# Two extra constant matmuls on TensorE after the scores of each attention unit

## What was changed

After the scores and the softmax of unit i have been put in the plan, a step `warm` is put there too. Only TensorE acts on it: it takes the next bank of the ring and multiplies the 128x128 identity with the first 256 columns of the constants, twice, into the same place. The first product's semaphore marks the bank as full, the second's as free again. Nothing reads the bank. The step has no cost in the plan, so the background work stands where it stood between the steps.

```diff
@@ -417,6 +417,7 @@ run_units
                         add_load(("bias", units[i]["bias"]), None)
                     emit(("score", l, s, kind, i), cost)
                     emit(("soft", l, s, kind, i))
+                    emit(("warm", l, s, kind, i))
                 if 1 <= i <= n:
                     emit(("scale", l, s, kind, i - 1))
                 if 2 <= i < n + 2:
@@ -820,6 +821,10 @@ TensorE's program
                         key = un["key"] + ("s", a)
                         bk = fill(key)
                         fills(nc.tensor.matmul(bk[:, 0:w], un["q"], kk, start=True, stop=True), key)
+                elif op == "warm":
+                    bk = fill(step)
+                    fills(nc.tensor.matmul(bk[:, 0:N], ident, consts[:, 0:N], start=True, stop=True), step)
+                    frees(nc.tensor.matmul(bk[:, 0:N], ident, consts[:, 0:N], start=True, stop=True), step)
                 elif op == "turn":
                     _, l, s, kind, i = step
                     un = units_of[(l, s, kind)][i]
```

## The computation

```python
def neighbourhood_attention(q, k, v, k_ctx, v_ctx, rpb):   # 8 heads of 64; each segment of 256 tokens
    s_loc = where(valid, q . k * scale + bias, NEG_INF)     # latent keys in a window, with a bias
    s_ctx = q . k_ctx * scale                               # 256 context keys
    p = softmax(concatenate([s_loc, s_ctx]))
    return p[..., :n_loc] @ v + p[..., n_loc:] @ v_ctx

def mla_attend(qn, qr, kn, kr, v):                          # 8 heads, query and key 64 + 32 wide
    p = softmax((qn . kn + qr . kr) * MLA_QK_DIM ** -0.5)
    return p @ v

def trunk_layer(...):
    a, m, s = neighbourhood attention, latent attention, spatial gating of h = modulate(rms_norm(x))
    x += mod * ((g_a * (a @ w_b0) + g_s * (s @ w_b1) + g_m * (m @ w_b2)) @ w_out)
    h2 = modulate(rms_norm(x))
    x += mod * peer_ffn(h2)

def peer_ffn(h, ...):
    idx, gate = top 16 experts of each head                 # product keys
    act = gelu(exp_u[idx] . h)
    return sum over heads and k of gate * act * exp_v[idx]
```

## The kernel as it stood

| | |
|---|---|
| time, median of 3 | 5470.74 us (5467.77 to 5484.56) |
| the profiled execution's own time | 5477.72 us |
| its span | 5475.9 us |
| TensorE matmul busy | 4325.7 us (79%), 19168 instructions |
| VectorE, ScalarE, GpSimd busy | 3042.9 us (56%), 1237.9 us (23%), 2781.0 us (51%) |
| mean granted clock of TensorE | 0.868 |
| HBM traffic | 301 GB/s over the span |
| chain that ended last | TensorE 44%, GpSimd 17%, VectorE 14%, DMA 13% |

### Its profile

The page is one execution under the profiler, slowest core; times in us unless marked ns, Lnnn a source line. Parts: engine busy times, 40 slices in busy tenths (PEclk is TensorE's granted clock), DMA queues, the critical chain, the costliest instruction groups (busy, mean ns, idle before and its releaser), DMA issues.

```text
span 5475.9 us, 57373 instructions
## 1 busy us (share of the span) xinstructions
PE 4325.7 (79%) x19168; PEld 2414.8 (44%) x19168; DVE 3042.9 (56%) x8176; ACT 1237.9 (23%) x3643; POOL 2781.0 (51%) x2566
## 2 busy tenths in 40 slices
PE   7989888888988878987855558999788799655555
PEld 4467643433675345653411115668534455211111
DVE  1211767886127876466666542531687655777643
ACT  1421122444212331122211113540233111111111
POOL 0000466777205755666677770000376566777776
PEclk9789898989998889998966688999888999877778
DMA  5544799999638988999999992114698899999999
GB/s 195 192 158 141 268 368 366 369 348 363 222 125 313 341 295 332 400 379 374 362 360 375 391 396 93 57 54 156 232 332 326 317 358 396 386 399 392 374 404 359
DMA packets 464130, 1651.73 MB, mean 302 GB/s; under 512 B 51168, under 2 KB 57440, under 8 KB 463840
## 3 DMA queue, kind: packets, MB, share of 16 engines
q0 software_dynamic: 368640, 1342.34, 64.6%
q1 hardware_dynamic: 95200, 305.73, 15.5%
HBM read 1645.77 MB, written 2.10 MB: 301 GB/s over the span
## 4 chain that ended last, share of the span: by engine, by line
PE 44%; POOL 17%; DVE 14%; DMA 13%; issue 7%; ACT 4%; SPq 0%; DVEq 0%; POOLq 0%; ACTq 0%; PEldq 0%
PE banks L654 16%; DMA vb<-in_peer_v_dram,idx 11%; PE banks L935 9%; POOL vb L1458 9%; POOL ub L1447 8%; DVE ub L1398 5%; PE banks L743 4%; PE banks L670 3%; PE banks L822 2%; PE banks L845 2%; PE banks L833 1%; PE banks L783 1%; DMA ub<-in_peer_u_dram,idx 1%; DMA wring<-w_gate_dram 1%; PE banks L907 1%
## 5 line engine op out<-in xcount | busy, mean ns | idle before, releaser
L1447 POOL DMA_INDIRECT ub<-in_peer_u_dram,idx x1280 | 1416.6, 1107 | 2116.7 <-DVE idx L1386 1336.1
L935 PE MATMUL banks<-vb,dg 128*64 128x512 f32 x5120 | 1574.2, 743 | 696.8 <-DMA vb<-in_peer_v_dram,idx 638.7
L1398 DVE CUSTOM_DVE_ANT_0 ub<-ub,h2cur 128x1024 f32<-128x1024 f32 x1280 | 1530.2, 1222 | 618.9 <-DMA ub<-in_peer_u_dram,idx 494.2
L1458 POOL DMA_INDIRECT vb<-in_peer_v_dram,idx x1280 | 1363.8, 1065 | 561.2 <-issue 340.5
L935 PEld LDWEIGHTS banks<-vb,dg 128*64 128x64 f32 x5120 | 405.1, 159 | 1608.3 <-issue 1356.4
L654 PE MATMUL banks<-region,wring 128*128 128x256 f32 x3840 | 884.3, 390 | 39.3 <-ACT region L999 25.3
L654 PEld LDWEIGHTS banks<-region,wring 128*128 128x128 f32 x3840 | 738.8, 195 | 220.3 <-issue 108.6
L1146 ACT ACTIVATE dg<-consts,wgt 128x64 f32<-128x64 f32 x1280 | 358.5, 338 | 851.8 <-PE banks L935 434.3
L654 PE MATMUL banks<-h2T,wring 128*128 128x256 f32 x1280 | 315.4, 404 | 21.4 <-ACT h2T L999 21.4
L1341 DVE SCALAR_TENSOR_TENSOR region<-region,banks 128x256 f32<-128x256 f32 x120 | 50.5, 421 | 487.6 <-PE banks L654 487.4
L743 PE MATMUL banks<-region,wring 128*128 128x256 f32 (+1 forms) x1056 | 260.2, 406 | 48.0 <-ACT region L999 48.0
(11 more groups left out here) (146 smaller groups left out, 3776.2 us busy)
## 6 DMA issues: line engine op xcount, KB each, us to landing
wring<-w_gate_dram SPq DMA_DIRECT2D x120, 512.0 KB, 4.5
wring<-w_mod_dram SPq DMA_DIRECT2D x96, 512.0 KB, 4.7
wring<-w_pq_dram SPq DMA_DIRECT2D x80, 512.0 KB, 5.8
wring<-w_branch_dram SPq DMA_DIRECT2D x60, 512.0 KB, 5.0
wring<-w_out_dram SPq DMA_DIRECT2D x40, 512.0 KB, 4.2
ub<-in_peer_u_dram,idx POOLq DMA_INDIRECT x1280, 6.6
vb<-in_peer_v_dram,idx POOLq DMA_INDIRECT x1280, 6.7
region<-in_na_rpb_dram SPq DMA_DIRECT2D x64, 256.0 KB, 3.2
```

The lines of the kernel that those rows point to most:

```text
L935: ins = nc.tensor.matmul(bank(ACC[a])[64 * g:64 * g + 64, :], dg[:, n % DG_RING, :], vb[:, n % V_RING, a * 512:(a + 1) * 512], start=first ...
L1398: nc.vector.tensor_tensor_reduce(out=ub[:, n % U_RING, :], in0=ub[:, n % U_RING, :], in1=h2cur[:, g, :], scale=1.0, scalar=0.0, op0=ALU.mu ...
L1447: pool.indirect_dma_start(ub[:, n % U_RING, :], None, u_rows, bass.IndirectOffsetOnAxis(ap=idx[:, u % IDX_RING, j:j + 1], axis=0)).then_in ...
L1458: pool.indirect_dma_start(vb[:, n % V_RING, :], None, v_rows, bass.IndirectOffsetOnAxis(ap=idx[:, u % IDX_RING, j:j + 1], axis=0)).then_in ...
```

## On the chip

New time over old: 1.0125, so slower.

The kernel got slower: 5539.03 us, the median of 7 runs (5530.51 to 5554.36), against 5471.74 us of the kernel before (now 8 runs); the ratio is 1.0125, 95% interval 1.0109 to 1.0140, which is 68 us (60 to 77). The profiled execution took 5541.25 us, its span is 5539.5 us, 63.6 us longer than the one of before.

What follows compares the result with a forecast made beforehand. TensorE was taken to bound the second layer's neighbourhood and following latent attention, the gathers 48 units beside them; 31 + 18 + 22 + 15 + 20 = 106 us more gave 5575 us, range 5530 to 5615.

Steps and rivals of the forecast that it cites:

- The forecast of 31 us: Second layer's neighbourhood attention: TensorE alone sets the time, a pair costs 0.99 us, so 32 units give 31 us.
- The 16 latent units that follow: Second layer's latent attention after the neighbourhood attention: 16 us of added columns plus 2 us waiting for a later unit's exponential.
- The context units: 32 units, 31 us of added work, TensorE clock only 0.75; denser work may raise it, so 22 us counted.
- The 48 units of the first layer: Units beside the expert gathers, 850 to 1369 us: gathers bound them, so 15 us counted of 47 us added.
- the 32 latent units of segment B: Last two latent stages, beside gathers: 32 us added, DMA at 0.87 and 0.90, TensorE idle 84 us; 20 us counted.
- The strongest rival: All attention stages: products lift the clock to full, more than paying their 157 us, giving about 5455 us; faster 0.05.
- The rival's own sum of 170 us: TensorE time lost to the clock over all profiled attention stages, some 170 us, about 37 us in the context units.

## Review

### Why the prediction was right, and its terms too large

The main cause of the slowdown lies in the 48 attention units of the second layer that run with no gathers (the expert layer's transfers) beside them. TensorE had next to no idle time there before (busy 105.00 of 105 us in the neighbourhood attention), and one unit followed the other every 3.74 us there and every 3.60 us in the latent attention. With the change they follow every 4.65 and 4.70 us. In the 32 neighbourhood units that is the products' plain time on TensorE, 29 us; in the 16 latent units it is a wait for a PSUM bank, 15 us, which runs beside the products and is the longer of the two. With the change made in these 48 units alone the kernel was slower by a ratio of 1.0064 (1.0043 to 1.0086), 35 us of the whole change's 68; with the change in the other 112 units it was 1.0037 (1.0014 to 1.0059), 20 us.

- The forecast of 31 us for the second layer's neighbourhood attention, a pair of products at 0.99 us fully on the path, was right in kind: the stage got 29 us longer, 32 units of 0.91 us each. The price taken from the scores (1.48 us for 768 columns) was 0.08 us too high.
- The 16 latent units that follow were put at 18 us: 16 for the columns and 2 for a wait for a bank. They gave 15, but the split was wrong, and it is luck that the sum came near. A unit of 768 keys has five jobs for the ring of five banks (two of scores, two of transposes, one of values), so each job met its own bank; with a sixth the value product takes the bank of scores that haven't been read. With the ring turned and no product made, these units already take 4.70 us, the same as with the products. With the products made and the ring untouched they take 4.46.
- That wait is strong by itself: with the ring turned and no product made the kernel was slower by 1.0093 (1.0068 to 1.0117), 51 us, since the neighbourhood units wait too (4.42 us a unit). With the products made into a bank that was going to be overwritten anyway, and the ring untouched, it was slower by 1.0138 (1.0113 to 1.0163), 76 us. Either half of the change costs most of it or all, because the products run in the very gap that the ring opens. So to keep the products and put back the ring alone gained 0.24 us in each of these latent units (4.70 to 4.46), nothing in the neighbourhood units (4.65 in both), and nothing in the kernel's time (the intervals of 68 and 76 us overlap).
- The context units were put at 22 us and gave about 7 by the two traces. This is where the profile of before misled: it shows 16 of them at a clock of 0.74 in 73.0 us, and a second profile of the same instructions showed 0.84 and 64.5 us. Against that one the context units cost about 14. So the term was too large against either.
- The 48 units of the first layer that were put at 15 us gave 14, and the 32 latent units of segment B, put at 20, gave 16. That they came so near is in part luck: in the execution where the same first layer ran ahead of an unchanged stage, they gave 6 and 8. The forecast's reason, that the gathers bound these stages, was only half the truth. What fits into TensorE's idle time is hidden and the rest isn't: in the first layer's neighbourhood attention the first pair cost 4 us and two further products in each unit 12 more.
- The terms add up to 81 us by stages, not 106. (By the forecast's own sum, 5575 us is 1.9% above the time before and not over 2%.) Of the two profiled executions the one with the change is 63.6 us longer, since a long stretch without attention took 18.8 us less. Most of that is scatter: it was 7.6 us less with nothing changed ahead of it, and 5.3 with the whole first layer changed; the other runs had 8.2 (ring alone), 6.7 (products alone) and 16.7 (four products). So the profile of before had this stretch slower than every other one. Whether the change gives back anything there stays open, for each of these is a single execution.
- The strongest rival was that a lifted clock pays for all of it. It is real but small. In the first layer's neighbourhood attention the clock went from 0.91 to 0.96, and TensorE was busy 16.6 us more for 27.5 us of products (32 times 0.86 us): an estimated 11 us of its time saved there. But in the steady second-layer stage it had been 1.00 already (3403.3 to 3507.0 us of the kernel before), and there was nothing to win. The rival's own sum of 170 us lost to the clock (busy time times one less the clock) is also too large: the five stretches that it names give 136. Over the thirteen stretches with attention units alone it is an estimated 95 us before and 60 after, and none of that was won in the second layer's three stretches without gathers (13 before, 14 after). Over the whole kernel the clock went from 0.868 to 0.883.

The Trainium skill, "TensorE: Matmul & The Clock Gate", section "What's actually happening", says that the throttled state is the default and that activity releases it. The trace agrees as far as it goes: beside the gathers and in the context units the denser work had the higher clock (0.96 against 0.91, 0.97 against 0.74 and 0.84). At the start of the second layer's neighbourhood attention it doesn't show: TensorE was busy 15.88 of the first 15.90 us, at a clock of 0.50. The same page, section "A second HAM failure mode: psum-queue depth-cycling", tells of a bf16 kernel in which stepping through the PSUM banks left small idle times between groups of matmuls, at which the clock fell and rose again. That isn't seen in this float32 kernel: with the ring turned and no products, TensorE was busy 77.50 of 90 us of the second layer's neighbourhood attention, with a wait in every unit, at a clock of 1.00.

### What to carry to other kernels

Before adding work to "warm" an engine, read the clock in the very stage, in steady state: where the engine is already busy all the time at full clock, as in the stage here that ran at 1.00, each product costs its whole length. Where the engine has idle time, added work hides in it up to the amount that there is, and a higher clock mostly gains time that wasn't on the path. An added job that takes a buffer from a ring has a second cost, apart from its own time: see which older job the next ones now wait for. Test the two apart, since they may hide in each other, as 51 and 76 us made 68 here. A part of the kernel that an experiment leaves unchanged is a free second look at the kernel before: use it before explaining a difference. The same instructions gave 37 us in one pair of profiles here and 20 in another.

### What the runs showed of the hardware

- A float32 product of 128x128 with 128x256 costs 0.86 us for a pair at full clock (the kernel with the products alone, in the second layer's latent units, clock 1.00: 3.60 to 4.46 us a unit), 0.43 us each. In the neighbourhood units the pair cost 0.91 (3.74 to 4.65 us a unit).
- The same instruction stream, 16 context units, ran at a granted clock of 0.74 and took 73.0 us in one execution, and 0.84 and 64.5 us in another, of kernels that are the same up to and far beyond that point. In this kernel a short stage's clock from a single profile was no measure.
- A dense stream didn't by itself start at full clock: the second layer's neighbourhood attention began at 0.50, that is 1.2 GHz throughout, for 13.2 us with TensorE busy 10.60 us (before) and for 15.9 us with TensorE busy 15.88 us (with the change). With four products it was 0.79 over the first 13.1 us. The 20 us ahead of the stage had run at 0.96, 0.97 and 0.97.
- One job more for each unit in a ring of five PSUM banks, with no work in it, cost 0.68 us (3.74 to 4.42) and 1.10 us (3.60 to 4.70) a unit, by the waits alone.
